# Input LayerNorm of a decoder layer as two fused VectorE instructions per tile

## The diff under test

The norm of a tile is now two `scalar_tensor_tensor` instructions of VectorE: (x - mean) * weight in place, then that times the reciprocal deviation, plus the bias, into `hb0`. ScalarE still computes the reciprocal deviation and the small columns, without the wide activation; GpSimd's bias is gone, so its queue goes straight on to the next weight loads, which wait for their buffers. VectorE's order is now statistics and norm of one tile, then the next.

```diff
@@ -403,7 +403,7 @@
-        ln_xn = sig("ln_xn", range(NLN + 19)); ln_g = sig("ln_g", range(NLN)); ln_b = sig("ln_b", range(NLN))
+        ln_xn = sig("ln_xn", range(19)); ln_mo = sig("ln_mo", range(9)); ln_g = sig("ln_g", range(NLN)); ln_b = sig("ln_b", range(NLN))
...
@@ -820,14 +820,12 @@
 
             def ln0_norm(t):
                 q, R = t % 4, LN_ROWS[t]
-                xt = xst[t % 3]
                 rstd(sm_[q], mv_[q], R, ln_mv, ln_lg, ln_rs, t)
                 e.wait_ge(ln_rs.sem, ln_rs.at[t])
                 act(sm_[q][:R, 1:2], sm_[q][:R, 3:4], AF.Copy, scale=sm_[q][:R, 0:1]).then_inc(ln_nb.sem)
                 e.wait_ge(ln_nb.sem, ln_nb.at[t])
                 if t >= 9:
-                    act(mvs[:R, t - 9, :], sm_[q][:R, 0:2], AF.Copy, scale=ALPHA)
-                act(xt[:R], xt[:R], AF.Identity, scale=sm_[q][:R, 0:1], bias=sm_[q][:R, 1:2]).then_inc(ln_xn.sem)
+                    act(mvs[:R, t - 9, :], sm_[q][:R, 0:2], AF.Copy, scale=ALPHA).then_inc(ln_mo.sem)
 
             def ln0_evac(t):
                 b0 = 4 + 2 * (t % 2)
@@ -1114,18 +1112,26 @@
                     ins = e.bn_stats(out=stt_[q][:R, i, :], in_=xst[t % 3][:R, i * 512:(i + 1) * 512])
                 ins.then_inc(ln_bn.sem)
                 e.wait_ge(ln_bn.sem, ln_bn.at[t])
-                if t >= 4:
-                    e.wait_ge(ln_xn.sem, ln_xn.at[t - 4])
+                if t >= 13:
+                    e.wait_ge(ln_mo.sem, ln_mo.at[t - 13])
+                elif t >= 4:
+                    e.wait_ge(ln_nb.sem, ln_nb.at[t - 4])
                 e.bn_aggr(out=mv_[q][:R, :], in_=stt_[q][:R].rearrange("p a b -> p (a b)")).then_inc(ln_ag.sem)
                 e.wait_ge(ln_ag.sem, ln_ag.at[t])
                 scalar(sm_[q][:R, 3:4], mv_[q][:R, 0:1], -1.0, ALU.mult).then_inc(ln_mv.sem)
 
             def ln0_gain(t):
-                R = LN_ROWS[t]
-                e.wait_ge(ln_xn.sem, ln_xn.at[t])
+                q, R = t % 4, LN_ROWS[t]
                 if t == 0:
                     e.wait_ge(ld_A, 16)
-                tensor(xst[t % 3][:R], xst[t % 3][:R], lnA[:R], ALU.mult).then_inc(ln_g.sem)
+                fused(xst[t % 3][:R], xst[t % 3][:R], mv_[q][:R, 0:1], lnA[:R], ALU.subtract, ALU.mult).then_inc(ln_g.sem)
+                if t == 0:
+                    e.wait_ge(ld_B, 16)
+                if t >= 2:
+                    e.wait_ge(ln_T.sem, ln_T.at[t - 2])
+                e.wait_ge(ln_rs.sem, ln_rs.at[t])
+                e.wait_ge(ln_g.sem, ln_g.at[t])
+                fused(hb0[t % 2][:R], xst[t % 3][:R], sm_[q][:R, 0:1], lnB[:R], ALU.mult, ALU.add).then_inc(ln_b.sem)
 
             def pre_gate(h):
                 d, b = lnp[h % 2], bp[h % 2]
@@ -1319,11 +1325,9 @@
             scalar(noml, oml, -1.0, ALU.mult)
             e.wait_ge(omlf_d, 1)
             scalar(nomlf, omlf, -1.0, ALU.mult).then_inc(cols_d)
-            ln0_stats(0)
-            for t in range(1, NLN):
+            for t in range(NLN):
                 ln0_stats(t)
-                ln0_gain(t - 1)
-            ln0_gain(NLN - 1)
+                ln0_gain(t)
             e.wait_ge(masks, 4)
             for P in range(4):
                 for x in range(6):
@@ -1525,15 +1529,6 @@
                 R = OWN_TILES[t][1]
                 e.tensor_tensor(out=resid[t][:R], in0=resid[t][:R], in1=lnB[:R], op=ALU.add).then_inc(n_bf.sem)
 
-            def ln0_bias(t):
-                R = LN_ROWS[t]
-                e.wait_ge(ln_g.sem, ln_g.at[t])
-                if t == 0:
-                    e.wait_ge(ld_B, 16)
-                if t >= 2:
-                    e.wait_ge(ln_T.sem, ln_T.at[t - 2])
-                e.tensor_tensor(out=hb0[t % 2][:R], in0=xst[t % 3][:R], in1=lnB[:R], op=ALU.add).then_inc(ln_b.sem)
-
             def load_states(h):
                 if h >= 2:
                     e.wait_ge(a_o.sem, a_o.at[(h - 2, 2)])
@@ -1548,8 +1543,6 @@
             e.memset(mask_own[:, 0:1], 0.0).then_inc(masks)
             e.memset(mask_pre[:, 16:TP].rearrange("p (c t) -> p c t", t=128)[:, :, 0:1], 0.0)
             e.memset(mask_pre[:, 0:1], 0.0).then_inc(masks)
-            for t in range(NLN):
-                ln0_bias(t)
             load_units(U_ZP + 1, U_OWN + 3)
             load_states(0)
             for n, (kind, j) in enumerate(OWN_ORDER):
```

More of the change, by code:

```diff
@@ L440, in build_nc @@
         n_bn = ln_bn.part(NLN, 9); n_mv = ln_mv.part(NLN, 9); n_lg = ln_lg.part(NLN, 9); n_rs = ln_rs.part(NLN, 9)
-        n_nb = ln_nb.part(NLN, 9); n_xn = ln_xn.part(NLN, 9); n_T = sig("n_T", range(9)); n_ea = sig("n_ea", range(9))
+        n_nb = ln_nb.part(NLN, 9); n_xn = ln_xn.part(0, 9); n_T = sig("n_T", range(9)); n_ea = sig("n_ea", range(9))
         n_bf = sig("n_bf", range(9)); n_gs = sig("n_gs", range(19)); n_bs = sig("n_bs", range(17)); y_bl = sig("y_bl", range(2)); n_ag = ln_ag.part(NLN, 9); y_ag = ln_ag.part(NLN + 9, 9); n_g = n_gs.part(0, 9); n_b = n_bs.part(0, 9)
@@ L448, in build_nc @@
         y_bn = ln_bn.part(NLN + 9, 9); y_mv = ln_mv.part(NLN + 9, 9); y_lg = ln_lg.part(NLN + 9, 9); y_rs = ln_rs.part(NLN + 9, 9)
-        y_nb = ln_nb.part(NLN + 9, 9); y_xn = ln_xn.part(NLN + 9, 10); y_g = n_gs.part(9, 10); y_b = n_bs.part(9, 8)
+        y_nb = ln_nb.part(NLN + 9, 9); y_xn = ln_xn.part(9, 10); y_g = n_gs.part(9, 10); y_b = n_bs.part(9, 8)
         st_y = sem("st_y")
```

## The computation

```python
def _layernorm(x, g, b):
    mu = jnp.mean(xf, axis=-1, keepdims=True)
    var = jnp.mean(jnp.square(xf - mu), axis=-1, keepdims=True)
    return ((xf - mu) * lax.rsqrt(var + LN_EPS) * g + b)

xp = _layernorm(concatenate([meta, x_prompt], axis=1), ln0_g, ln0_b)   # input norm: the change
xs = _layernorm(x_sample, ln0_g, ln0_b)
# one layer, D_MODEL 2048, D_FF 5632, 8 heads:
proj = x @ w_in                       # q, z, v, g, gate_b, gate_c, xin
o = chunked gated linear attention(q, z, v); o = rmsnorm(o) * gnorm_g * silu(g)
y_b = gate_b * conv3(gate_c * xin)
h = _layernorm(ALPHA * x + concatenate([o, y_b]) @ w_o, ln1_g, ln1_b)
out = _layernorm(ALPHA * h + (silu(h @ w_gate) * (h @ w_up)) @ w_down, ln2_g, ln2_b)
```

## Where the time went without the edit

| | us |
|---|---|
| three timed runs | 2017.80, 2045.55, 2267.39 (median 2045.55) |
| profiled execution, its own time | 2019.82 |
| its span, slowest core | 2018.2 |
| busy TensorE / VectorE / ScalarE / GpSimd | 1810.2 / 892.7 / 460.3 / 413.0 |

### Its profile

The page is one execution under the profiler, slowest core; times in us unless marked ns, Lnnn a source line. Parts: engine busy times, 40 slices in busy tenths (PEclk is TensorE's granted clock), DMA queues, the critical chain, the costliest instruction groups (busy, mean ns, idle before and its releaser), DMA issues.

```text
span 2018.2 us, 30613 instructions; the slowest of 8 cores (2006.6 to 2018.2 us)
## 1 busy us (share of the span) xinstructions
PE 1810.2 (90%) x12049; PEld 1131.7 (56%) x12049; DVE 892.7 (44%) x1357; ACT 460.3 (23%) x772; POOL 413.0 (20%) x208
## 2 busy tenths in 40 slices
PE   1899776999999987977879999999999999999986
PEld 1798443565656556865544545455555656555632
DVE  4662445444444438565035454423425151523158
ACT  3673444333333322035000000000000000000023
POOL 4463110111111117437510000000000000000015
PEclk9899878999999998998989999999999999999998
DMA  9632854787888669806456767553543553544413
GB/s 205 150 130 30 74 46 39 63 73 69 71 71 72 57 125 226 117 1 74 73 110 113 140 111 135 105 99 48 84 76 50 84 67 59 84 71 55 84 52 147
DMA packets 298704, 178.81 MB, mean 89 GB/s; under 512 B 142905, under 2 KB 287473, under 8 KB 293299
## 3 DMA queue, kind: packets, MB, share of 16 engines
q0 software_dynamic: 257792, 115.35, 48.7%
q1 hardware_dynamic: 40481, 61.11, 9.8%
q10 hardware_dynamic: 292, 0.40, 0.1%
HBM read 274.22 MB, written 17.97 MB: 145 GB/s over the span
## 4 chain that ended last, share of the span: by engine, by line
PE 79%; DVE 7%; issue 6%; ACT 3%; DMA 3%; POOL 1%; another core or an unknown queue 0%; DVEq 0%; ACTq 0%; POOLq 0%; SPq 0%
PE ps L760 16%; PE ps L763 16%; PE ps L678 15%; PE ps L800 15%; PE ps L504 6%; PE ps L720 5%; PE ps L661 2%; ACT arC L813 2%; DVE arC L1100 2%; DMA arC<-xp 1%; DMA slots<-w_o 1%; DVE arC L1178 1%; DVE arC L1135 1%; PE ps L621 1%; POOL rsamp L1535 1%
## 5 line engine op out<-in xcount | busy, mean ns | idle before, releaser
L678 PE MATMUL ps<-arB,slots 128*128 128x363 bf16 (+1 forms) x2304 | 384.2, 324 | 0.4 <-ACT arC L813 0.4
L1100 DVE TENSOR_TENSOR arA<-misc,ps 128x363 bf16<-128x363 f32 x132 | 70.3, 533 | 577.0 <-ACT misc L813 577.0
L678 PEld LDWEIGHTS ps<-arB,slots 128*128 128x128 bf16 x2304 | 225.3, 100 | 134.6 <-issue 19.0
L813 ACT ACTIVATE misc<-ps 128x363 f32<-128x363 f32 (+4 forms) x149 | 69.1, 465 | 888.8 <-PE ps L763 886.7
L1100 DVE TENSOR_TENSOR arC<-arC,ps 128x512 f32<-128x512 f32 x320 | 218.6, 686 | 88.3 <-PE ps L800 66.2
L800 PE MATMUL ps<-slots,arA 128*128 128x512 bf16 (+1 forms) x1008 | 249.3, 381 | 1.3 <-DVE arC L1100 1.1
L760 PE MATMUL ps<-arB,slots 128*128 128x363 bf16 (+1 forms) x1296 | 216.2, 321 | 19.4 <-DVE arA L1100 18.5
L763 PE MATMUL ps<-arB,slots 128*128 128x363 bf16 (+1 forms) x1200 | 197.3, 318 | 0.0
L760 PEld LDWEIGHTS ps<-arB,slots 128*128 128x128 bf16 x1296 | 126.2, 99 | 96.3 <-issue 24.6
L800 PEld LDWEIGHTS ps<-slots,arA 128*128 128x128 bf16 (+1 forms) x1008 | 95.3, 99 | 131.2 <-issue 28.6
L800 PE MATMUL ps<-arA 128*128 128x512 bf16 (+1 forms) x576 | 153.7, 380 | 12.8 <-DMA slots<-w_down 8.5
(11 more groups left out here) (164 smaller groups left out, 1830.3 us busy)
## 6 DMA issues: line engine op xcount, KB each, us to landing
slots<-w_in POOLq DMA_DIRECT2D x55, 512.0 KB, 9.7
arC<-xo SPq DMA_DIRECT2D x16, 1024.0 KB, 8.3
slots<-w_down POOLq DMA_DIRECT2D x14, 1024.0 KB, 11.5
slots<-w_gate POOLq DMA_DIRECT2D x13, 1024.0 KB, 14.2
slots<-w_up POOLq DMA_DIRECT2D x12, 1024.0 KB, 10.2
arA<-w_up POOLq DMA_DIRECT2D x9, 1024.0 KB, 10.1
arC<-xp SPq DMA_DIRECT2D x8, 1024.0 KB, 9.3
arA<-w_gate POOLq DMA_DIRECT2D x8, 1024.0 KB, 14.6
```

What stands on the lines that cost most here:

```text
L678: ins = e.matmul(ps[:, gi, 0:c1 - c0], lhsT=wv[:, k, :], rhs=xnT[:, k, c0:c1], start=(k == 0), stop=(k == KC - 1))
L813: return e.activation(out=out, in_=in_, func=func, bias=bias, scale=scale)
L1100: return e.tensor_tensor(out=out, in0=in0, in1=in1, op=op)
```

## On the chip

The kernel needs nearly the same time, 0.34% less.

| | before | changed |
|---|---|---|
| median of 20 runs, us | 2020.91 | 2014.85 |
| ratio of the fast runs, 95% interval | | 0.9966 [0.9953, 0.9980] |
| span of the profiled execution, slowest core | 2018.2 | 2012.6 |
| mean span of its eight cores | 2012.8 | 2007.8 |
| first key projection (`L661`, `Sf`) starts, mean of the cores | 200.6 | 197.0 |

By the medians the change made the kernel 6.1 us faster, 0.3%; by the ratio it is 0.34%, with an interval from 0.20% to 0.47%.

What follows compares the result with a forecast made beforehand. The gain lies in the first 80 us, capped by DMA engines full until about 69 us; TensorE paces the rest at 7.88 us per tile. Net 6 us less at the stage's end: 2019.8 - 6, about 2014 us, range 2002 to 2030.

Steps and rivals of the forecast that it cites:

- The forecast time: Input norm stage ends 6 us sooner, later stages only shift: 2019.8 - 6, about 2014 us; within 2% 0.95.
- its 4 to 8: Start of the stage: of TensorE's 6.75 us gap and the slow clock behind it, some 4 to 8 us come back.
- the slow clock behind the gap: TensorE's slow clock after its 6.75 us idle before the transposes at 73.61; counted within the 4 to 8 us regained.
- The cap by the DMA engines: First 80 us: DMA engines full until about 69 us, fourth value weight delayed; third tile's 12 us lead mostly lost.
- VectorE's cost: Per tile on VectorE: 2.47 + 0.65 + two fused instructions of 2.3 to 2.4 + 0.1, about 8.0 us against TensorE's 7.88.
- The way to end slower: Both wide fused instructions take 3.8 us: tile 10.9 us, stage ends 30 us later, 2050 us; slower by over 2% 0.03.

Runs made afterwards that it cites:

- second pair: Changed kernel unchanged, run again beside the kernel before on the second chip: ratio 0.9968 [0.9956, 0.9980], core span 2005.9 us against 2011.7.

## Afterwards

### Why the prediction was right

**The forecast time, 6 us less by the start of the stage.** Forecast 2014 us; measured 2014.85 against 2020.91 (ratio 0.9966 [0.9953, 0.9980]). The place is right as well. From the sixth tile (83.1 us before, 79.5 changed) to the end of the stage TensorE works without a gap, at 7.88 us per tile, in both kernels, and the key projection that ends the input norm starts at 197.0 us in place of 200.6 (means of eight cores in the first two profiles). That is 3.6 of the 5.0 us by which the mean core got shorter in these profiles; in a second pair the changed kernel's stage ended at 194.7 us and its cores were 5.9 us shorter than those of the kernel before. The 1.4 us behind the stage in the first pair are within the scatter of cores, and I do not explain them. The prediction put all 6 us at the end of the stage, and 3.6 were measured there, a little under its 4 to 8: that the total came out within 1 us of the forecast is in part luck.

**What the main cause is.** Before, TensorE waited 6.75 us for the fifth tile at 73.6 us. VectorE's product for that tile stood behind the statistics of the sixth, and these waited 9.45 us for a load asked for late. The change removes this. The time moves by only 0.3% because TensorE then waits for a weight instead, a mean of 8.5 us, ending at 65.5 to 70.8 us, and counted at the same work this last wait ends only 3.3 us earlier than the old one. The prediction also counted on part of the slow clock behind the gap; that did not come back, since the clock falls in the new wait as well (2.1 us lost before, 1.9 changed). Two runs show that either half of the change is enough to remove the old wait: the new order of VectorE alone, with the wide activation and GpSimd's add kept, made a core 5.0 us shorter (2005.8 against 2010.9), with the fifth tile at 66.1 us without a wait; the fused instructions alone, in the old order, made it 9.5 us shorter (2001.4 against 2010.9).

**The cap by the DMA engines.** The prediction said that they are full until about 69 us (the slices of the trace say 66 us before, 72 changed), that earlier loads of x delay the fourth value weight by some microseconds, and that most of the tiles' lead is lost so. Right, and larger than I thought: the weight lands 62.6 us after its issue in place of 56.6, and TensorE waits 5 to 12 us for it in all eight cores of the profile, 11.11 in the slowest. In the sixteen cores profiled with the changed kernel the weight's landing ranges from 56.7 to 65.5 us, and the key projection starts at 189.6 us in the core with the first value and at 199.9 in the one with the last. With loads of x from the seventh tile on held until the weight was in, it landed after 54.4 us in place of 60.4, and the stage ended 2.6 us earlier. With the sixth held as well it landed after 52.4, but then the sixth tile itself was late and the stage ended at 198.0. The weight and the loads of x share the DMA engines, and the end of the stage goes by whichever comes last.

The Trainium skill, DMA: Bandwidth & Descriptors, section on queues, rings and completion order, says that each DMA engine takes turns between the queue rows that have work, a packet at a time. The runs agree in this: loads of x on SyncE's queue land about 10 us after they are asked for, while the weights queued on GpSimd's side wait for each other. The fourth value weight has three of its size ahead of it in that queue. In core 1 of the kernel before the four land at 30.9, 41.1, 52.3 and 61.7 us, some 10 us apart; in core 6 of the changed kernel, where loads of x are open all the time from 23 us on, at 29.4, 43.4, 57.6 and 70.6, some 14 us apart. They do not show the turns themselves.

**VectorE's cost.** Forecast 2.3 to 2.4 us for each fused instruction and about 8.0 us per tile, with 1 to 2 us lost over twelve tiles. They took 2.34 and 2.35 us. Alone, a tile takes VectorE 7.8 us (statistics start at 46.38 and 54.18), a little under TensorE's 7.88, so nothing is lost: at 75.87 us it is VectorE that has waited 8.48 us for TensorE. The term was 0.2 us too large: half of that is the two fused instructions, which took 2.34 and 2.35 where the sum has up to 2.4, and the rest the gaps between instructions. The margin is thin, 0.1 us per tile.

**What I did not see.** The change has two parts, the fused instructions and VectorE's new order (the norm of a tile ahead of the statistics of the next), and I took the new order for a part of the gain. On top of the fused instructions it is a loss. With the order put back, the key projection starts at 189.5 to 192.8 us, against 194.7 and 197.0 (means of the eight cores in two profiles), and cores are 9.5 us shorter than before and not 5.9. The two figures are from different chips, each beside the kernel before on its own; the starts of the key projection, 3.5 to 5.8 us apart, say the same. The old order asks for the loads of the fourth to seventh tiles later, and the weight lands after 57.5 us. So the forecast sum came out near with the delay of the weight as one lump; that some 3.6 us of the possible 9.5 were given back by asking for x too early is known from the runs alone. That TensorE's order keeps the fifth tile, ready at 54.3 us in the slowest core, behind the weight's first use at 70.8 was not tried otherwise.

**The way to end slower.** The prediction's strongest way to 2050 us rested on wide fused instructions of 3.8 us, as products beside a busy GpSimd take. None took more than 2.35, since GpSimd has no wide work left in this stage. Before, the product that began at 49.99 us, while GpSimd's add of 47.09 to 51.60 ran, took 3.76 us where others took 2.29: 1.5 us longer, against 1.6 us of overlap. The Trainium skill, SBUF — State Buffer, section on two separate sides, says that a VectorE operation with two SBUF inputs and a GpSimd operation that reads SBUF exclude each other from a shared port for their whole length, and do not share its bandwidth; this row agrees with it.

### What to carry to other kernels

Where an engine is idle only at the start of a stage, ask which arrivals gate it, and look for the transfer that they share the DMA engines with: making buffers free earlier moves loads forward, and these can push back the one transfer that the next step waits for. Shorter work per tile and an earlier order of requests are two changes; measure each alone, because the second can take back over a third of what the first gives (here 3.6 of 9.5 us). A fixed distance between one event and the end of a stage (here 117.5 us from the sixth tile's transposes) tells where in the stage a change can act, as long as nothing behind the event is made late: with the load of the seventh tile held back the distance grew to 122.3 us.

### What I had not expected of the hardware

A weight of 1 MB asked for at 5.1 us lands 50 to 65 us later, while loads of x of the same size, asked for 17 us and more after it on another queue, land in 9 to 12 us in the same stretch. Most of that is its place as the fourth in its queue: the weights of that queue land 9 to 14 us apart. Its landing differs by 10 us between cores of one profile of the kernel before (50.2 to 60.7 us) and by nearly 9 us over two profiles of the changed kernel (56.7 to 65.5 us), where the end of the stage follows it.
